# Dilated attention beside projections: key pieces of 128 over zero-padded values, and one group of attention products per step

## The edit

All key chunks become 128 rows high. `v_tiles` now gives tiles that start 64 ahead of each multiple of 128, over a buffer of v that has 64 zero columns at either end (`v_pad`); every chunk of a window is then one of these tiles, and is shared by neighbours. Where a tile sees 192 keys, the 64 columns of probabilities that lie outside are set to zero by VectorE (`stale`), four small memsets per pair. ScalarE's copies no longer fall into runs of heights. In dilation 4 there are 9 value tiles instead of 12.

On TensorE a step is now one group: scores of the next tile, transposes of this tile, value products of the *previous* tile; then all 18 products (6 in the last unit). The value products thus come one step later, and so do VectorE's copies of the output. The first scores of a unit are issued in the last step of the unit before it (for a new pair: in the middle of the 48 products at the pair's end; for the first pair: 24 products ahead of its first unit). The values are transposed behind the first two thirds of the products of steps 0 and 1, and no longer at the unit's begin. VectorE and ScalarE follow that order; at a pair's end VectorE softens the next pair's first scores between `combine` and `gate`, and ScalarE takes their exponentials behind both copies of v.

```diff
 def v_tiles(g):
-    if g == 2:
-        return [(P * t, P) for t in range(QT)]
-    span = S if g == 0 else S // 4
-    out = []
-    for c in range(0, S, span):
-        out += [(c, BAND)] + [(c + BAND + P * j, P) for j in range(span // P - 1)]
-        out += [(c + span - BAND, BAND)]
-    return out
+    return [P * t for t in range(QT)] if g == 2 else [P * j - BAND for j in range(QT + 1)]
+
+
+
+def v_fills(g):
+    tiles = v_tiles(g)
+    return [tiles[f:f + 4] for f in range(0, len(tiles), 4)]

 def chunks(g, t):
+    return [t] if g == 2 else [t, t + 1]
+
+
+
+def stale(g, t):
+    if g == 2 or (t > 1 and not (g == 0 and t == QT - 1)):
+        return None
     _, _, lo, hi = q_tile(g, t)
-    if g == 2:
-        return [(0, P, t)]
-    v0 = t if g == 0 else (t // 2) * 3 + t % 2
-    return [(max(lo, P * c), min(hi, P * c + P) - max(lo, P * c), v0 + c) for c in range(2)]
+    return (0, lo) if lo else (hi, 4 * BAND) if hi < 4 * BAND else None
...
         k_sb = take(2, S)
-        v_ch = take(S)
-        v_nat = take(12, P)
+        v_pad = take(S + 2 * BAND)
+        v_ch = v_pad[:, BAND:BAND + S]
+        v_nat = take(QT + 1, P)
...
-                for c, (a, n, _) in enumerate(chunks(g, t)):
+                for c in range(len(chunks(g, t))):
                     for e in range(2):
-                        mm = pe.transpose(ps_pt[0:n, (2 * c + e) * P:(2 * c + e + 1) * P],
-                                          s_sb[:, t % 2, e, a:a + n], ident[:, :])
+                        mm = pe.transpose(ps_pt[:, (2 * c + e) * P:(2 * c + e + 1) * P],
+                                          s_sb[:, t % 2, e, P * c:P * c + P], ident[:, :])
                 mm.then_inc(pt_done, 1)

-            def weigh_values(g, t, G):
+            def weigh_values(g, slot, t, G):
+                cs = chunks(g, t)
+                pe.wait_ge(vt_evicted, G // 24 * 8 + (FILL0[slot] + cs[-1] // 4 + 1 + V_FREE))
                 pe.wait_ge(pt_evicted, G + (1 + PT_FREE))
                 pe.wait_ge(o_evicted, G + O_FREE)
-                cs = chunks(g, t)
                 for e in range(2):
-                    for c, (_, n, vt) in enumerate(cs):
+                    for c, vt in enumerate(cs):
                         mm = pe.matmul(ps_o[:, e * HD:e * HD + HD],
-                                       p_t[0:n, t % 2, (2 * c + e) * P:(2 * c + e + 1) * P],
-                                       v_nat[0:n, vt, e * HD:e * HD + HD], start=(c == 0), stop=(c == len(cs) - 1))
+                                       p_t[:, t % 2, (2 * c + e) * P:(2 * c + e + 1) * P],
+                                       v_nat[:, vt, e * HD:e * HD + HD], start=(c == 0), stop=(c == len(cs) - 1))
                 mm.then_inc(pv_done, 1)

-            def turn_values(g, slot, F):
-                tiles = v_tiles(g)
-                for f in range(0, len(tiles), 4):
-                    pe.wait_ge(vt_evicted, F + (FILL0[slot] + f // 4 + 1))
-                    bank = ps_v[(FILL0[slot] + f // 4) % 2]
-                    for j, (c, n) in enumerate(tiles[f:f + 4]):
-                        mm = pe.transpose(bank[0:n, j * P:j * P + P], v_ch[:, c:c + n], ident[:, :])
-                    mm.then_inc(vt_done, 1)
-
-
-            def unit(slot, Pn, own_v, w0, par, per_slot):
+            def turn_values(g, slot, Pn, f):
+                fill = FILL0[slot] + f
+                pe.wait_ge(vt_evicted, Pn * 8 + (fill + 1))
+                for j, c in enumerate(v_fills(g)[f]):
+                    mm = pe.transpose(ps_v[fill % 2][:, j * P:j * P + P], v_pad[:, BAND + c:BAND + c + P],
+                                      ident[:, :])
+                mm.then_inc(vt_done, 1)
+
+
+            def first_scores(slot, Pn, own_v):
+                for n in range(2):
+                    pe.wait_ge(proj_evicted[n], own_v + EV_FREE)
+                scores(SLOTS[slot], slot, 0, Pn * 24 + 8 * slot)
+
+
+            def unit(slot, Pn, own_v, w0, par, per_step):
                 g = SLOTS[slot]
                 G0 = Pn * 24 + 8 * slot
-                pe.wait_ge(proj_evicted[0], own_v + (1 + EV_FREE))
-                pe.wait_ge(proj_evicted[1], own_v + (1 + EV_FREE))
-                if slot == 0:
-                    pe.wait_ge(ot_evicted, Pn * 2 + OT_FREE)
-                scores(g, slot, 0, G0)
-                turn_values(g, slot, Pn * 8)
                 for t in range(QT):
                     if t + 1 < QT:
                         scores(g, slot, t + 1, G0 + (t + 1))
-                    project(w0, par, 3 * per_slot * t, per_slot)
+                    elif slot < 2:
+                        first_scores(slot + 1, Pn, own_v + 3)
                     turn_probs(g, t, G0 + t)
-                    project(w0, par, 3 * per_slot * t + per_slot, per_slot)
-                    weigh_values(g, t, G0 + t)
-                    project(w0, par, 3 * per_slot * t + 2 * per_slot, per_slot)
+                    if t:
+                        weigh_values(g, slot, t - 1, G0 + (t - 1))
+                    elif slot:
+                        weigh_values(SLOTS[slot - 1], slot - 1, QT - 1, G0 - 1)
+                    before = per_step * 2 // 3
+                    project(w0, par, per_step * t, before)
+                    if t == 0:
+                        for n in range(2):
+                            pe.wait_ge(proj_evicted[n], own_v + (1 + EV_FREE))
+                        if slot == 0:
+                            pe.wait_ge(ot_evicted, Pn * 2 + OT_FREE)
+                        turn_values(g, slot, Pn, 0)
+                        turn_values(g, slot, Pn, 1)
+                    elif t == 1 and g != 2:
+                        turn_values(g, slot, Pn, 2)
+                    project(w0, par, per_step * t + before, per_step - before)
+                if slot == 2:
+                    weigh_values(g, slot, QT - 1, G0 + (QT - 1))

             def pair(p, last):
                 Pn = p
                 W = p * 10
-                unit(0, Pn, W + 2, W + 3, 1, 6)
-                unit(1, Pn, W + 5, W + 6, 0, 6)
-                unit(2, Pn, W + 8, W + 9, 1, 2 if last else 6)
+                unit(0, Pn, W + 2, W + 3, 1, 18)
+                unit(1, Pn, W + 5, W + 6, 0, 18)
+                unit(2, Pn, W + 8, W + 9, 1, 6 if last else 18)
                 if not last:
-                    project(W + 9, 1, 144, 48)
+                    project(W + 9, 1, 144, 24)
+                    first_scores(0, Pn + 1, W + 12)
+                    project(W + 9, 1, 168, 24)
...
-            project(0, 0, 48, 96)
+            project(0, 0, 48, 72)
+            pe.wait_ge(v_padded, 1)
+            first_scores(0, 0, 2)
+            project(0, 0, 120, 24)
...
+                if stale(g, t):
+                    a, b = stale(g, t)
+                    dve.memset(s_sb[:, t % 2, :, a:b], 0.0)
...
+            def first_soften(slot, Pn, p):
+                if slot == 0:
+                    dve.wait_ge(xch_written, Pn * 48 + XW_FREE)
+                soften(SLOTS[slot], slot, 0, Pn * 24 + 8 * slot, Pn, p)
+
+
             def unit(slot, Pn, p, w0, kinds, gs, per_step):
                 g = SLOTS[slot]
                 G0 = Pn * 24 + 8 * slot
-                if slot == 0:
-
-                    dve.wait_ge(xch_written, Pn * 48 + XW_FREE)
-                soften(g, slot, 0, G0, Pn, p)
                 for t in range(QT):
                     if t + 1 < QT:
                         soften(g, slot, t + 1, G0 + (t + 1), Pn, p)
-                    take_output(slot, t, G0 + t)
+                    elif slot < 2:
+                        first_soften(slot + 1, Pn, p)
+                    if t:
+                        take_output(slot, t - 1, G0 + (t - 1))
+                    elif slot:
+                        take_output(slot - 1, QT - 1, G0 - 1)
                     for c in range(2 * len(kinds)):
                         if evicted_at_step(c, per_step) == t and kinds[c // 2] in "qz":
                             take_out(kinds[c // 2], c % 2, gs, (G0 // QT + 1) % 2, w0 + c // 2)
+                if slot == 2:
+                    take_output(slot, QT - 1, G0 + (QT - 1))
...
                 combine(Pn)
+                if not last:
+                    first_soften(0, Pn + 1, p + 1)
                 gate(Pn, p, W + 9)
...
+            dve.memset(v_pad[:, 0:BAND], 0.0)
+            dve.memset(v_pad[:, BAND + S:], 0.0).then_inc(v_padded, 1)
+            first_soften(0, 0, 0)
...
+            def take_values(g, slot, Pn, f):
+                fill = FILL0[slot] + f
                 act.wait_ge(pv_done, Pn * 24 + (8 * slot + PV_FREE))
-                for f in range(0, len(tiles), 4):
-                    F = Pn * 8 + (FILL0[slot] + f // 4)
-                    bank = ps_v[(FILL0[slot] + f // 4) % 2]
-                    act.wait_ge(vt_done, F + 1)
-                    part = tiles[f:f + 4]
-                    mv = None
-                    for a, b in runs([n for _, n in part]):
```

(20 more changed lines are left out.)

21 lines of the change are left out of this document (7 added, 14 removed).

## What the kernel has to compute

```python
ATTN_GROUPS = ((128, 1), (512, 4), (2048, 16))     # window, dilation; 8 heads of 64 in each
def banded_attention(q, k, v, bias, half):         # half = window // (2 * dilation) = 64
    ...
    s = jnp.einsum('bnqhd,bnkhd->bnhqk', qp, kb)
    s = s * (hd ** -0.5) + bias[None, None]
    s = jnp.where(mask[None], s, NEG_INF)          # |key - query| <= 64, key inside the sequence
    m = jnp.max(s, axis=-1, keepdims=True)
    p = jnp.exp(s - m)
    l = jnp.sum(p, axis=-1)
    o = jnp.einsum('bnhqk,bnkhd->bnqhd', p, vb)
    ...
def dilated_attention_mixer(h, w_in, w_out, rel_bias):
    proj = h @ w_in                                # 1024 x (9 * 512 + 512)
    ...
    wts = jax.nn.softmax(jnp.stack(lses, 0), axis=0)
    o = jnp.einsum('gbsh,gbshd->bshd', wts, jnp.stack(outs, 0))
    return (o * jax.nn.silu(z)) @ w_out
```

## Baseline

| | |
|---|---|
| time, median of 3 runs | 1645.82 us (1644.89 to 1647.81) |
| span of the profiled execution, slowest core (core 7) | 1646.6 us |
| spans of the eight cores in it | 1635.9 to 1646.6 us |
| TensorE matmul busy | 1351.0 us, 82% of the span |
| VectorE, ScalarE, GpSimd busy | 57%, 37%, 23% |
| mean granted TensorE clock, core 7 | 0.920 |
| the attention units, from the first scores to the last value product | about 114 to 778 us |

### Profiler output for the unedited kernel

One profiled execution on the slowest core, in us unless ns is written; L12 is line 12 of the kernel. 1 busy time (PEld: TensorE's weight loads), 2 busy tenths in 40 slices (PEclk: granted clock), 3 DMA queues, 4 the chain that ended last, 5 costly groups with the idle time before them and its releaser, 6 DMA issues. The chain is left out here.

```text
span 1646.6 us, 19643 instructions; the slowest of 8 cores (1635.9 to 1646.6 us)
## 1 busy us (share of the span) xinstructions
PE 1351.0 (82%) x7331; PEld 1135.1 (69%) x7331; DVE 935.0 (57%) x1706; ACT 605.2 (37%) x1493; POOL 374.1 (23%) x180
## 2 busy tenths in 40 slices
PE   2379999999989998998579677878787878887776
PEld 1268877787877787776456567767676767767566
DVE  4413245323532254224568796888888887788743
ACT  3133333333333333333133433444444444444322
POOL 1311112011211112110333531323223232233113
PEclk9789999999999999998689798999999988998688
DMA  6520120021101200111320220212121121112003
GB/s 175 138 66 26 53 63 28 27 65 52 39 26 53 66 26 26 52 27 43 117 90 2 80 80 17 62 29 62 29 61 30 44 47 36 55 31 54 10 4 100
DMA packets 77530, 86.10 MB, mean 52 GB/s; under 512 B 30524, under 2 KB 62044, under 8 KB 77180
## 3 DMA queue, kind: packets, MB, share of 16 engines
q1 hardware_dynamic: 77436, 84.85, 18.5%
HBM read 75.16 MB, written 14.39 MB: 54 GB/s over the span
## 5 line engine op out<-in xcount | busy, mean ns | idle before, releaser
L2030 POOL TENSOR_TENSOR w_lo<-w_raw,w_hi 128x1024 fp32r<-128x1024 f32 (+1 forms) x88 | 209.1, 2377 | 877.7 <-ACT w_hi L1666 877.7
L562 PE MATMUL bank<-h_hi,w_hi 128*128 128x512 f32 x688 | 300.6, 437 | 29.5 <-ACT w_hi L1666 25.0
L562 PE MATMUL bank<-h_hi,w_lo 128*128 128x512 f32 x688 | 275.0, 400 | 0.0
L562 PE MATMUL bank<-h_lo,w_hi 128*128 128x512 f32 x688 | 272.9, 397 | 0.0
L1143 DVE COPY arena<-bank 128x128 f32<-128x128 f32 x96 | 28.0, 291 | 277.2 <-PE bank L656 277.2
L1712 ACT ACTIVATE arena<-bank 128x256 f32<-128x256 f32 (+2 forms) x136 | 52.5, 416 | 312.3 <-PE bank L645 312.3
L562 PEld LDWEIGHTS bank<-h_hi,w_hi 128*128 128x128 f32 x688 | 132.0, 192 | 50.0 <-ACT w_hi L1666 25.4
L562 PEld LDWEIGHTS bank<-h_hi,w_lo 128*128 128x128 f32 x688 | 131.3, 191 | 29.4
L562 PEld LDWEIGHTS bank<-h_lo,w_hi 128*128 128x128 f32 x688 | 132.3, 192 | 19.3
L1132 DVE SCALAR_TENSOR_TENSOR arena<-bank,arena 128x384 f32<-128x384 f32 (+2 forms) x96 | 52.4, 546 | 153.5 <-PE bank L633 124.8
L1419 DVE TENSOR_TENSOR arena<-arena 48x30 f32<-48x30 f32 (+14 forms) x240 | 119.3, 497 | 8.2 <-DMA arena<-blocks 1.7
(11 more groups left out here) (240 smaller groups left out, 2614.5 us busy)
## 6 DMA issues: line engine op xcount, KB each, us to landing
w_raw<-d_wA SPq DMA_DIRECT2D x40, 512.0 KB, 3.8
w_raw<-d_wB SPq DMA_DIRECT2D x40, 512.0 KB, 3.8
arena<-d_xT SPq DMA_DIRECT2D x16, 512.0 KB, 8.9
arena<-gate_rows SPq DMA_DIRECT2D x24, 256.0 KB, 4.5
bias_copies<-bias_rows SPq DMA_DIRECT2D x1, 4608.0 KB
arena<-xch SPq DMA_DIRECT2D x8, 528.0 KB, 4.1
xch<-arena SPq DMA_DIRECT2D x4, 528.0 KB, 5.1
xch<-arena SPq DMA_DIRECT2D x8, 264.0 KB, 3.8
```

The lines of the kernel that those rows point to most:

```text
L562: mm = pe.matmul(ps_proj[n][:, :], wt, ht, start=(r == 0), stop=(r == per - 1))
L2030: pool.tensor_tensor(w_lo[:, b, 0:n], w_raw[:, b, 0:n], w_hi[:, b, 0:n].bitcast(F32), ALU.subtract).then_inc(w_lo_done, 1)
```

## Measured

Change in run time: -4.0%.

The changed kernel takes 0.9604 of the time before (95% interval 0.9571 to 0.9636): 1581.0 and 1583.8 us, where the median was 1646.8. Now and then one die of the chip runs at a lower granted clock, whatever the kernel; the times here are of executions without that. In a second comparison on one chip the ratio was 0.9598 (0.9578 to 0.9617). The forecast was 1586 us in 1574 to 1610.

The account below looks back on a forecast made before the run. TensorE was taken as the only full engine in the attention units (about 114 to 778 us). Terms -23 - 1 - 34 - 1 + 5 - 2 = -56, taken as -60, gave 1586 us, range 1574 to 1610.

Parts of the forecast that it names:

- Height, -23 us: Value groups mixing 64 and 128 rows, in 40 of 96 steps, fall from 1.46 to 0.90 us: 23 us less.
- Waits removed, -34 us, and 5 us of new ones: TensorE's waits at units' begins and pairs' ends go, 34.3 us; new waits for first exponentials, 3.8 us, taken as 5.
- a rival's argument: Waits moved, not removed: VectorE's z stands ahead of the next tile's bias; all of 30 us back, 1616 us, chance 0.07.
- Last unit, -2 us: Waits for probability copies go (-2.7), the wait behind VectorE's z grows (+1.2), the last value group is covered (-0.5).
- One group instead of three, 0 us: Joining scores, transposes and value products in each step costs nothing, with bounds of -4 to +14 us.
- up to 4 us: Lower bound for joining the groups: up to 0.04 us of edges saved per step, 4 us.
- the rival in which it falls in each group: Clock falls during each step's small products and transposes: +2.0 us x 96 = +190, 1776 us, chance 0.04.
- The term of 1.3 us for the lower level: Lower clock around two of the pair ends, counted as 1.3 us to be gained with the removed waits.
- The sum: All terms together: -56 us with roundings, taken as -60, from a span of 1646.6 us to 1586 us.
- the last 4 us "for group prices read over all steps": Added to the terms' -56 us for group prices read over all steps instead of one: some 4 us more, giving -60.

Follow-up runs that it names:

- e1: The kernel before with only the padded values and 128-row key chunks, its order of work kept: 0.9863 of the time before.
- e2: The changed kernel with the 64- and 128-row chunks of before, so the new order of work alone: 0.978 of the time before.
- e4: The kernel before with value products reordered so a mixed group has two changes of height for four: 0.9939 of the time before.
- e5: The changed kernel with ScalarE's first exponentials of each pair placed between the copies of v's first and second half: 0.9558 of the time before.
- e3: The changed kernel with a third of each step's products again between scores, transposes and value products: 0.9564 of the time before.
- e8: The changed kernel with the edits of e3 and e5 together: 0.9559 of the time before.
- e9: The kernel of e5 with two thirds of the products ahead of the transposes in steps 4 and 5 of dilation 1 units: 0.9538 of the time before.

## Looking back

### Why the prediction held, step by step

- **Height, -23 us.** Right, and shown three ways: e1 (25.9 us at the full clock, of which the fewer value transposes and shorter waits for the copies are 1.3 and 1.2), e2 (24.4 us), e4 (0.14 us per change of height). The loads take nearly the same time at either height, 184 and 190 ns, which agrees with the Trainium skill (TensorE: Matmul & The Clock Gate, LDWEIGHTS), by which a load's time goes by its columns. A sum made by that rule alone would have missed this term: what costs is how closely products follow, not how long a load lasts.
- **Waits removed, -34 us, and 5 us of new ones.** The removed ones are gone as told, the combined output's although it had only 0.3 us to spare. The new ones were mis-sized: 3 x 0.6 + 3.0 for ScalarE's copy ahead of the exponentials, where I had 3 x 0.7 + 1.7. The 1.3 us missing are the function table's load, which I hadn't put on this path. Of the 0.6, one half would have been VectorE's even with ScalarE free (e5). Three waits of 0.8 behind z I had only as a rival's argument and not in the sum. 7.2 us in all for 5.
- **Last unit, -2 us.** The stall behind z is 3.5 us by the rows (707.40 - 703.07 less four scores of 0.22), as I put it (2.3 + 1.2). The waits of each step for the copy of the probabilities are gone too: the trace has no idle time ahead of any value product.

```profile
703.07 1.02 PE L628 MATMUL bank<-arena 128*128 128x256 f32 x4
707.40 0.63 PE L640 MATMUL bank<-ident,arena 128*128 128x128 f32 x4 [3.31 <-issue]
```

- **One group instead of three, 0 us.** The joint is free, as said. But this term was mis-sized twice over. The joined group saves 3.2 to 3.5 us (e3, e8), in the pitch of the products behind it; I had this as "up to 4 us" and took zero. And it takes cover from the exponentials, 6 us of waits, of which I had a part under the new waits. Netted, it cost 2.5 us at the full clock, and 4.9 on the slowest core.
- **The clock.** Over the units it rounded to 1.00; the rival in which it falls in each group is ruled out. The groups of 2.0 us of small products and transposes in each step of 6.08 kept it. By the Trainium skill (TensorE: Matmul & The Clock Gate, PE-mode transpose) a transpose doesn't count as busy time in the way of a product; in these steps that took nothing from the clock. The term of 1.3 us for the lower level was too small: on the slowest cores the stretch lost 9.4 us to it before and 6.4 after, so 3.0. The lower level at the pairs' ends is gone, and so is part of that in the last unit; a new piece stands behind the first pair's wait.
- **The sum.** -62 in the stretch for -60 looks better than it is. The terms add up to -56, and the last 4 us "for group prices read over all steps" have no working behind them; the heights, the one group price that matters, came out at 24 to 25 for 23 + 1. What stands in their place, at the full clock: 58.9 us, of which 24.4 are heights, 28.6 are waits (39.3 before by the prediction's rows, 10.7 now: 7.2 and the stall of 3.5), 3.4 the joined group, and 2.5 I can't name. The clock gives 3.0 more. The two large terms were right in mechanism and size; that the rest summed so closely is in part luck. That the whole time fell by 65 needs no further cause than the spread of the second layer.

### What to carry to other kernels

Price a group of small matmuls from the product before it to the second product after it, by form; two forms of the same count at 1.46 and 0.90 us were the whole hint at the padding. When the number of groups changes, price the pitch behind them too. Before a gain of a few microseconds is believed, take out what the granted clock gave or took on that core. Where short products of 32-bit operands alternate between two heights, try padding the contraction to one. When groups are joined, ask how long each of their inputs had before: the work may get cheaper and a wait appear that is longer. Put filler in front of the input that comes late, and only there (e9).

### Not expected of the hardware

A change between 64 and 128 rows of the stationary operand costs 0.14 us on TensorE, whichever way it goes, while a full 128-row product of 64 columns follows the one before it by 0.11 us. A change of the stationary operand's columns costs nothing here: the kernel before transposed probabilities of 64 and 128 columns by turns at the same 0.44 us for four. ScalarE's first exponential carries a table load of 1.28 us, which shows only when TensorE waits for that very instruction. And one and the same stall of 3.5 us in the last unit was followed by the lower clock for longer on some cores than on others, at a cost of 0 to 3.4 us in e5_exp_first.
